# Moving the w_down loads of experts 1 to 29 from SyncE's DMA queue to ScalarE's

### What does this kernel compute?

```
def expert(acc, xs):
    wu, bu, wd, bd, g = xs
    gu = x @ wu + bu
    gate, up = gu[:, :D_FF], gu[:, D_FF:]
    gate = jnp.minimum(gate, SWIGLU_LIMIT)
    up = jnp.clip(up, -SWIGLU_LIMIT, SWIGLU_LIMIT)
    glu = gate * jax.nn.sigmoid(SWIGLU_ALPHA * gate)
    y = ((up + 1.0) * glu) @ wd + bd
    return acc + g[:, None] * y, None

acc, _ = lax.scan(expert, jnp.zeros_like(x), (w_up, b_up, w_down, b_down, combine.T))
```

### What does the change do?

The SyncE stream keeps the w_up chunks, the w_down of expert 0, and those of experts 30 and 31. The w_down of experts 1 to 29 is issued by ScalarE in its own queue, right behind `hT_out` of the same step, in one load of 4 MB each; the loads of experts 1, 2, 3, 28 and 29 were in halves before.

```diff
-DOWN_HALVES = [0, 1, 2, 3, E_LAST - 3, E_LAST - 2, E_LAST - 1]
+DOWN_HALVES = [0, E_LAST - 1]
 ...
-                chunks = order(2, E)
-                starts = [chunks.index(("down", e, None)) for e in (LOAD_FROM, LOAD_TO, E - 2)]
-                fixed(chunks[:starts[0]])
+                chunks = [(kind, e, c) for kind, e, c in order(2, E) if kind == "up"]
+                fixed(chunks[:2 * LOAD_FROM])
                 with sp.Fori(0, LOAD_LOOPS) as i:
                     e0 = sp.snap(i * LOAD_BODY + LOAD_FROM)
                     at0 = sp.snap(i * (6 * LOAD_BODY) + (R + freed(LOAD_FROM)))
                     for h in range(LOAD_BODY):
-                        down_whole(e0 + h, at0 + 6 * h)
-                        up_whole(e0 + (h + 2), h, 1, at0 + 6 * h)
-                        up_whole(e0 + (h + 3), 1 - h, 0, at0 + 6 * (h + 1))
-                fixed(chunks[starts[1]:starts[2]])
+                        for c in range(2):
+                            up_whole(e0 + (h + 2), h, c, at0 + 6 * h)
+                fixed(chunks[2 * LOAD_TO:])
 ...
+            def load_down(e, at):
+                act.wait_ge(moe_free, at + 6)
+                act.dma_start(down_buf.rearrange("p a b -> p (a b)"), w_down_v[e, :, :]).then_inc(down_loaded[0], 16)
+
-            def step(e, g):
+            def step(e, g, loaded, at):
                 if e:
                     woT_out(g - 1)
                 sigmoid(g)
                 hT_out(g)
+                if 0 < e < E - 2:
+                    load_down(loaded, at)
                 if e < E - 2:
                     xg_out(g + 3, e % 2, (e // 2) % 2, 0 if e else YB)
```

More of the change, by code:

```diff
@@ L469, in up_whole @@
                                  w_up_v[e, :, c, :]).then_inc(up_loaded[2 * parity + c][0], 16)
-                def down_whole(e, at):
-                    sp.wait_ge(moe_free, at + 6)
-                    sp.dma_start(down_buf.rearrange("p a b -> p (a b)"), w_down_v[e, :, :]).then_inc(down_loaded[0], 16)
                 def fixed(chunks):
@@ L490, in fixed @@
                             up_whole(e, e % 2, c, R + freed(e - 2))
[L491 to L496, removed]
                 first_free = [(O_done, 1), (kv_stored, 32), (unit_ready, 24), (unit_ready, 24), (br_done, KB),
@@ L908, in experts @@
                                          ACT.Copy).then_inc(woT_ready, 1)
+                N = r * PIECES
                 for e in range(FIRST_BODY):
-                    step(e, R + e)
+                    step(e, R + e, e, N + freed(e))
                 with act.Fori(0, LOOPS) as i:
                     g0 = act.snap(i * BODY + (R + FIRST_BODY))
+                    e0 = act.snap(i * BODY + FIRST_BODY)
+                    at0 = act.snap(i * (6 * BODY) + (N + freed(FIRST_BODY)))
                     for h in range(BODY):
-                        step(FIRST_BODY + h, g0 + h)
+                        step(FIRST_BODY + h, g0 + h, e0 + h, at0 + 6 * h)
                 for e in range(E - LAST_BODY, E):
-                    step(e, R + e)
+                    step(e, R + e, e, N + freed(e))
                 woT_out(R + E - 1)
```

### What did one profiled run look like?

How to read it: one execution, slowest core, us unless ns; L and a number is a source line. 1 busy time by engine, 2 the same in 40 slices (tenths; PEclk the granted TensorE clock), 3 DMA queues, 4 the chain that set the end, 5 groups by cost and what they waited for, 6 DMA issues and landing times.

```text
span 1137.2 us, 14086 instructions
## 1 busy us (share of the span) xinstructions
PE 1064.5 (94%) x5882; PEld 504.6 (44%) x5882; DVE 331.8 (29%) x622; ACT 168.8 (15%) x302; POOL 66.7 (6%) x107
## 2 busy tenths in 40 slices
PE   7999899999999998989899999898989899998996
PEld 6877699843333333333333333333333333333332
DVE  4776777522121212121212111212121212121113
ACT  4453135510000000000000000000000000000001
POOL 5050000200000000000000000000000000000000
PEclk9999999999999999999999999999999999999999
DMA  9998987899999999999999999999999999999995
GB/s 308 376 259 328 384 294 311 343 418 424 429 427 428 437 427 434 430 430 433 427 433 432 431 435 428 437 428 432 433 430 436 428 413 431 435 432 424 429 426 239
DMA packets 44487, 459.36 MB, mean 404 GB/s; under 512 B 3716, under 2 KB 16072, under 8 KB 26936
## 3 DMA queue, kind: packets, MB, share of 16 engines
q1 hardware_dynamic: 42808, 455.12, 95.9%
q0 software_dynamic: 1168, 2.81, 1.0%
q10 hardware_dynamic: 464, 0.79, 0.2%
HBM read 457.12 MB, written 1.57 MB: 403 GB/s over the span
## 4 chain that ended last, share of the span: by engine, by line
DMA 48%; PE 45%; DVE 2%; SPq 2%; issue 1%; ACT 1%; POOL 1%; POOLq 0%; DVEq 0%; ACTq 0%
DMA arena<-in_w_down_dram 39%; PE ps L1801 20%; PE ps L1762 12%; DMA ring<-in_w_up_dram 4%; DMA ring<-in_w_in_dram 3%; PE ps L1790 2%; PE ps L1742 1%; DMA ring<-in_w_ada_dram 1%; DMA ring<-in_rpb_dram 1%; SPq L429 1%; PE ps L1492 1%; SPq L425 1%; PE ps L1493 1%; PE ps L1663 1%; PE ps L1494 1%
## 5 line engine op out<-in xcount | busy, mean ns | idle before, releaser
L1762 PE MATMUL ps<-ring,arena 128*64 128x512 f32 x2048 | 453.7, 594 | 5.5 <-DMA ring<-in_w_up_dram 5.4
L1801 PE MATMUL ps<-arena,x 128*64 128x512 f32 x992 | 231.9, 622 | 42.4 <-DMA arena<-in_w_down_dram 42.4
L1762 PEld LDWEIGHTS ps<-ring,arena 128*64 128x64 f32 x2048 | 142.7, 137 | 273.8 <-issue 258.6
L1801 PEld LDWEIGHTS ps<-arena,x 128*64 128x64 f32 x992 | 73.6, 143 | 199.0 <-issue 143.7
L1301 DVE TENSOR_SCALAR x<-ps 128x512 f32<-128x512 f32 x32 | 22.1, 691 | 255.2 <-PE ps L1762 255.2
L1294 DVE TENSOR_SCALAR arena<-iota,cur 128x128 f32<-128x128 f32 x64 | 19.3, 344 | 260.2 <-PE ps L1772 260.0
L1316 DVE TENSOR_TENSOR late<-ps,gtf 128x512 f32<-128x512 f32 x64 | 41.2, 686 | 180.5 <-PE ps L1801 180.5
L654 POOL COPY selbuf<-sel 96x64 bf16 (+1 forms) x32 | 24.5, 766 | 841.9 <-DVE x L1302 839.5
L1790 PE MATMUL ps<-late,arena 64*128 64x512 f32 x264 | 65.6, 615 | 1.5 <-DVE late L1316 1.5
L878 ACT ACTIVATE x<-x 128x512 f32<-128x512 f32 x32 | 20.2, 630 | 283.8 <-DVE x L1301 283.8
L1742 PE MATMUL ps<-arena 128*128 128x128 f32 x496 | 60.7, 276 | 0.0
(11 more groups left out here) (272 smaller groups left out, 862.6 us busy)
## 6 DMA issues: line engine op xcount, KB each, us to landing
ring<-in_w_up_dram SPq DMA_DIRECT2D x51, 4096.0 KB, 29.2
arena<-in_w_down_dram SPq DMA_DIRECT2D x24, 4096.0 KB, 20.5
ring<-in_w_up_dram SPq DMA_DIRECT2D x25, 2048.0 KB, 12.2
arena<-in_w_down_dram SPq DMA_DIRECT2D x13, 2048.0 KB, 18.2
ring<-in_w_ada_dram SPq DMA_DIRECT2D x16, 1024.0 KB, 10.6
ring<-in_w_ada_dram SPq DMA_DIRECT2D x16, 512.0 KB, 10.1
ring<-in_w_in_dram SPq DMA_DIRECT2D x16, 512.0 KB, 9.7
ring<-in_w_in_dram SPq DMA_DIRECT2D x8, 1024.0 KB, 8.0
```

The source lines that it names most:

```text
L1762: ins = mm(ps[CAP * h:CAP * h + CAP, half, :].rearrange("q (p j) -> q p j", j=4), xgT[:, place, kk, CAP * a:CAP * a + CAP], w[:, half, :, ...
L1801: ins = mm(ps[CAP * n:CAP * n + CAP, YB, :], hT[:, j, CAP * h:CAP * h + CAP], w[:, jj, n * HALF:(n + 1) * HALF], start=(jj == 0), stop=(jj ...
```

### How long did it take before?

| what | value |
|---|---|
| time, median of 3 | 1139.18 us |
| profiled execution: its time, its span | 1139.19 us, 1137.2 us |
| PE busy | 1064.5 us (94%) |
| DVE, ACT, POOL busy | 331.8, 168.8, 66.7 us |
| bytes moved by DMA, mean rate | 459.36 MB, 404 GB/s |
| SyncE's queue | 455.12 MB, 95.9% of the 16 engines' span |
| 4 MB loads of w_up, issue to landing (median, count) | 29.2 us, 51 |
| 4 MB loads of w_down, issue to landing (median, count) | 20.5 us, 24 |
| TensorE's idle time before L1801, ended by a w_down load | 42.4 us |
| TensorE's idle time before L1762, ended by a w_up load | 5.4 us |

### What happened to the run time?

The edit cost 2.3% of the run time.

The changed kernel takes 1167.1 us (median of 4 runs, 1163.73 to 1168.05) against 1139.49 us for the kernel before in the same session: a ratio of 1.0229, 95% interval 1.0209 to 1.025. It is slower by about 28 us, and the span of the profiled execution grows by as much, from 1137.2 to 1165.2 us.

A forecast was written before the change was run, and what follows sets the result against it. The prediction took DMA bytes as the bound; the change moves none away, and w_down's gain and w_up's delay sum to near 0 over 30 experts, leaving only the rate: 1137.5 us, range 1129 to 1147 us.

The forecast's parts named there:

- What bounds the kernel: From about 230 us to the end of the loads, DMA bytes set the time: 29.1 us per expert at 432 GB/s.
- how long w_down takes in a queue of its own: For w_down beside one w_up stream: 19.4 us, 1 to 2 us sooner; TensorE waits for w_up instead, sum near 0.
- The gap at the end: At the end, w_up of expert 31 is in before w_down of 30 may be asked for: 3 to 4 us.
- The rate: Over 895 us, two streams overlapping better save 4.5 us; interleaved streams moving one per cent less make it 904 us.

### Why was the prediction wrong?

It forecast 1137.5 us, most likely no difference; the measured time is 1167.1 us, 28 us more than before and outside the range of 1129 to 1147 us.

**What bounds the kernel: right, but not to the end.** The prediction said that the time follows the bytes, from 230 us to the last load. That holds up to about 1105 us: DMA is busy all the time, and from 700 to 800 us it moves 430 GB/s after the change and 433 before. Two experts take 58.3 to 60.1 us, against 58.3. Behind that point the changed kernel is bound by TensorE, with DMA at a busy share of 0.18 for 12 us.

**The step that failed: how long w_down takes in a queue of its own, and so who waits.** The prediction took 4.19 MB at half of 432 GB/s, 19.4 us, called that 1 to 2 us sooner than in one queue, and let TensorE wait for w_up instead, so that nothing was gained or lost. Measured, TensorE waits for w_up 0.0 us and for w_down 65.8 us (5.4 and 42.4 before). The median landing, 19.8 us, is near the 19.4, but the loads alternate. When w_up's queue runs short for a while, w_down has the engines nearly to itself (98.7% of them from 744 to 748 us) and lands in 15 to 17 us, before TensorE needs it. The next one, with w_up beside it all the time, takes 22.9 us, 1 to 3 us more than before, and TensorE waits for that one. Its share was about right: in a stretch of 8 us with both queues at work the engines moved 54 packets of w_down and 52 of w_up, all of 32 KB. The data took 18 us (from about 709 to 727 us). What the sum left out is what stands around them: about 3 us from the issue at 705.88 us to the first packet, in which w_up alone was moved, and nearly 2 us from the last data to the landing at 728.75 us. The Trainium skill, "DMA: Bandwidth & Descriptors", section "Queues, rings and completion order", says that an engine goes round-robin between its queues packet by packet; the 54 and 52 packets of this trace agree. With 22.9 us, plus 0.8 us from the end of a down phase to the issue of the next load and 7.0 us of down phase, a cycle with a wait is 30.8 us (from 698.02 to 728.80 us), more than the 29.1 us that the bytes take. w_down, not w_up, was then the one behind, and w_up filled its buffers and stayed ahead.

**The gap at the end: foreseen, priced at 3 to 4 us, and called the smaller way to slower.** It is the way in which nearly all of the 28 us came. A lead of w_up costs nothing while DMA is busy; it costs where the loads run out and the compute has still to be done. At the down phase of expert 28 the changed kernel had moved 11.5 MB more than the kernel before, nearly three chunks of w_up, and that is 26.7 us at 430 GB/s. About half of it was there by expert 6 (6.0 MB); the rest came from expert 23 on, where the kernel before used up its own store of w_up (it moved 70.0 MB while it computed six experts, which hold 75.5 MB) and the changed one, with 75.7 MB, kept its store and kept waiting for w_down. The prediction looked at the last two loads alone and did not ask how much of what is left at that point is compute.

**The rate: small.** The changed kernel had moved 2.1 MB less by 1080 us, 4.9 us; the prediction had allowed for 9 us to the slower side and 4.5 us to the faster. It is a sixth of the loss. With w_up in 16 KB packets, and both queues still there, it was 0.6 MB less, so two queues need not cost even that.

**The main cause, as the runs show it.** w_down has one buffer and is needed at once; w_up has four and is needed later. The change gave both the same turn at the engines and let w_up ask as early as it could. Two runs show the two parts, each with its own change. With all loads in one queue and w_up asked for just as early, the kernel took 1154.6 us, ratio 1.0118: the order alone, without a second queue, costs about half. With both queues and the changed order, but w_up in 16 KB packets, so that w_down gets two thirds of the engines (66.6% measured) and lands in 18.6 us, it took 1145.9 us, ratio 1.0061: about three quarters of the loss go away when w_down's share grows. The parts overlap and do not add up to a sum, since a quicker w_down also lets less w_up run ahead (3.6 MB in place of 11.5). Holding w_up back by waits did not repair it: with every w_up chunk issued as late as in the kernel before it took 1285.8 us, with w_up's second chunks held until w_down had landed 1236.1 us, and with each of these for the last eight experts alone 1202.2 and 1176.2 us. In all four w_down still took about 21 to 25 us where TensorE waited for it, and the held loads left DMA idle at other times. A run in which w_down has the engines alone without such gaps was not made, nor one that splits the w_up loads and keeps 32 KB packets. In the run with 16 KB packets the same terms give most of what is left: 3.6 MB more moved at the down phase of expert 28 (8.5 us), 0.6 MB less by 1080 us (1.3 us), and 4.9 us less from that phase to the end, together 4.9 of the 5.2 us by which the profiled span is longer. Why w_up still got 3.6 MB ahead is open.

### What carries over to other kernels?

Where DMA is busy throughout, a queue is a ranking: put the load whose buffer is single and whose reader waits ahead of loads that have time. Two queues give up this ranking; here they gave each stream a share that went by the packet sizes and not by need. Price such a change by what is already in at a fixed point near the end: bytes that came early are paid for as idle engines behind it. If two queues must share, look at the size of their packets: halving w_up's moved w_down's share from a half to two thirds. And a mean time to landing can hide two kinds of loads, of which the compute waits for the slow one.

### What did the runs show of the hardware?

- Between two loaded queues the 16 engines go about packet for packet. With 32 KB on both sides the shares were 51.3% and 49.4%; with 32 KB against 16 KB, 66.6% and 36.1%.
- The load issued at 705.88 us, to an empty queue beside a loaded one, had no packet moved for about 3 us (the first after 709 us), and its landing came nearly 2 us behind its last data (727 to 728.75 us).
- Cutting w_up to 16 KB packets cost little rate: 439.70 MB to 1080 us, between the 440.28 of the kernel before and the 438.16 of the changed kernel.
- In the changed kernel the down phases that follow a wait of 4 us or more took 8.4 to 10.0 us for their 32 matmuls, against 7.04 us without a wait. In the one at 1084.28 us, behind 5.69 us of waiting, the granted clock was 0.50 of full speed, the level of 1.2 GHz, over the first 4.7 us; in the one at 756.20 us, without a wait, it was 1.00.
